# Dealing scan and ranking work by planned time in the seven-product projection loop, with GpSimd's passes cut in two

### Which function is being tuned?

```
h = rmsnorm(x, g_norm)                      # 1024 prompt tokens + 32 sample tokens, 2048 wide
z = h @ w_in                                # 2048 x 5712, split among the branches
score = sum_heads wi * relu(qi . ki)        # indexer: 16 heads, causal
idx = top_k(score, 256)                     # per query, 8 blocks of 128 queries
h_t = a * h_(t-1) + (bbar @ u)_t            # 32 groups x 64 complex states, over 1024 steps
y = Re(C h) + D u                           # then GELU and GLU
```

### What does the change do?

- The scan's turns start at chunk 16 rather than 15; the factors of the first batch are queued in chunk 15.
- `products`, `make` and `run_states` yield a planned time after each step, 1.25 us for most. A queue of such generators and the ranking's single steps (planned at 0.1 us + 0.15 us per 128 columns) are run by `background(us)` until the planned time is used up; scan work goes first. A slab has four such calls, of 17.4, 5.0, 2.6 and 9.2 us, ahead of C22, ahead of C11, ahead of the next slab's unit, and after it.
- The ranking starts in chunk 10: one step after every second head of the scores.
- At the first slab the last sums of the chunk loop, the size sum and the slab's scaling stand earlier in the queues of TensorE, ScalarE and VectorE, and the sums made on VectorE (`make_last`, `low_last`) are interleaved in groups of three.
- Each 128x1024 pass of GpSimd in the loop is two instructions over half the depth.
- Stores of ranked scores are tied to fixed slabs.

```diff
-START, PERIOD = 15, 7
+START, PERIOD = 16, 7
-RANK_BEFORE = [0, 3000, 0, 3000]
-RANK_FIRST = [7200, 7200, 2600, 7200, 7200, 1700, 6400]
-RANK_SECOND = [(2200, 3900), (2200, 3900), (0, 1300), (2200, 3900), (2200, 3900), (0, 900), (1800, 3400)]
+RANKS_FROM = 10
+STORE_RANKED = {1: 0, 5: 1, 8: 2, 10: 3, 12: 4}
+BACK = (17.4, 5.0, 2.6, 9.2)
...
-                    if (c, n, k) == (FIRST_S - 1, 2, 2):
+                    if (c, n, k) == (FIRST_S - 1, 1, 10):
                         sum_slab(0)
...
+                if c == FIRST_S - 1:
+                    high_sums(LATE_K - 2)
                 act.wait_ge(z_stored[sub], 16 * stores(c))
...
-                    if c >= SUMS_AT:
+                    if c < FIRST_S - 1:
                         high_sums(2 * (c - SUMS_AT))
-                    evac_z(c, 1, sub)
-                    if c >= SUMS_AT:
+                        evac_z(c, 1, sub)
                         high_sums(2 * (c - SUMS_AT) + 1)
-                    if c == FIRST_S - 1:
+                    else:
+                        high_sums(LATE_K - 1)
                         start_slab(0)
+                        evac_z(c, 1, sub)
                 evac_z(c, 2, sub)
...
+                if i == 0:
+                    for k in range(3):
+                        high_last(k)
                 if i:
                     finish(i - 1, "C21")
                     store_slab(i - 1, 1)
                 act.wait_ge(z_stored[0], 16 * stores(c))
                 evac_slab(i, "E1")
-                if i == 0:
-                    for k in range(4):
-                        high_last(k)
                 state_copy(c)
                 gelu(c)
                 high(i, "s1")
                 if i == 0:
-                    for k in range(4, LATE_K):
+                    for k in range(3, 6):
                         high_last(k)
...
                 evac_slab(i, "E6")
+                if i == 0:
+                    for k in range(6, LATE_K):
+                        high_last(k)
...
-                TT(w[:, 1, :, :], places(i)[x], w[:, 0, :, :], ALU.subtract).then_inc(w_split, 1)
+                TT(w[:, 1, 0:4, :], places(i)[x][:, 0:4, :], w[:, 0, 0:4, :], ALU.subtract)
+                TT(w[:, 1, 4:8, :], places(i)[x][:, 4:8, :], w[:, 0, 4:8, :], ALU.subtract).then_inc(w_split, 1)
...
-                TT(at[out], at[x], at[y], how).then_inc(s_made, 1)
+                TT(at[out][:, 0:4, :], at[x][:, 0:4, :], at[y][:, 0:4, :], how)
+                TT(at[out][:, 4:8, :], at[x][:, 4:8, :], at[y][:, 4:8, :], how).then_inc(s_made, 1)
...
+                    if c >= RANKS_FROM and h % 2:
+                        rank_step()
...
+            def background(us):
+
+                while us > 0:
+                    if states_work:
+                        cost = next(states_work[0], None)
+                        if cost is None:
+                            states_work.pop(0)
+                            continue
+                    else:
+                        cost = rank_step()
+                        if cost is None:
+                            return
+                    us -= cost
...
             for i in range(N_S):
                 c = FIRST_S + 2 * i
                 if i:
                     combine(i - 1, "C21")
+                states_work.append(of_states(c))
+                if i:
+                    background(BACK[0])
                 else:
-                    for k in range(LATE_K):
-                        make_last(k)
-                        if k:
-                            low_last(k - 1)
-                    low_last(LATE_K - 1)
-                work = of_states(c)
-                advance(work)
-                rank(budget())
+                    for ks in (range(3), range(3, 6), range(6, LATE_K)):
+                        for k in ks:
+                            low_last(k)
+                            if k + 3 < LATE_K:
+                                make_last(k + 3)
+                        background(2)
                 combine(i, "C22")
-                work = of_states(c + 1)
-                advance(work, 3)
-                rank(budget())
+                states_work.append(of_states(c + 1))
+                background(BACK[1])
                 combine(i, "C11")
-                advance(work, 1)
+                background(BACK[2])
                 if i + 1 < N_S:
                     set_slab_unit(i + 1)
-                advance(work)
-                rank(budget())
+                background(BACK[3])
             combine(N_S - 1, "C21")
-            rank(budget())
+            background(1000)
```

More of the change, by code:

```diff
@@ L106 @@
 RANKS = IDX_TILES[::-1]
[L109 to L133, removed]
 TWO_PI = 2 * np.pi
@@ L836, in _ @@
                 load_quarter(0, n)
+            of_turn(FIRST_S)
             sp.wait_ge(w_split, FIRST_S)
@@ L840, in _ @@
                 load_quarter(0, n)
-            for c in range(FIRST_S, FIRST_S + 3):
+            for c in (FIRST_S + 1, FIRST_S + 2):
                 of_turn(c)
@@ L860, in _ @@
                     load_ranked(1)
[L861 to L865, removed]
+                if i in STORE_RANKED:
+                    n = STORE_RANKED[i]
+                    store_ranked(n)
+                    if n + 2 < len(RANKS):
+                        load_ranked(n + 2)
             for n, (name, who) in enumerate((("out_ssm_re_p", 0), ("out_ssm_im_p", 0), ("out_ssm_re_s", 1), ("out_ssm_im_s", 1))):
@@ L875, in _ @@
             sp.wait_ge(out_stored, 4 * 16)
-            for n in range(len(RANKS)):
-                if RANKED_IN[n] + 1 >= N_S:
-                    store_ranked(n)
+            for n in range(len(STORE_RANKED), len(RANKS)):
+                store_ranked(n)
             sp.wait_ge(score_stored, stored_0 + 16 * (1 + len(RANKS)))
@@ L1705, in _, with rank_step @@
                     low_query(c, n)
+            rank_steps = 0
+            def rank_step():
+                nonlocal rank_steps
+                n, r = divmod(rank_steps, 2 * ROUNDS)
+                if n == len(RANKS):
+                    return None
+                if r == 0 and n:
+                    dve.wait_ge(score_loaded, loaded_0 + 16 * n)
+                sc = rank_place(n)
+                if r % 2 == 0:
+                    link(nc.vector.max(out=m8[:], in_=sc))
+                else:
+                    last = nc.vector.match_replace(out=sc, in_to_replace=m8[:], in_values=sc, imm_value=REPLACED)
+                    if r < 2 * ROUNDS - 1:
+                        link(last)
+                    else:
+                        last.then_inc(ranked, 1)
+                        dve.wait_ge(ranked, ranked_0 + n + 1)
+                rank_steps += 1
+                return 0.1 + 0.15 * (RANKS[n] + 1)
             for c in HOSTS:
@@ L1728, in _ @@
                     link(last)
[L1730 to L1748, removed]
+            STEP = 1.25
             def products(outr, outi, xr, xi, yr, yi, shape, sign=1):
@@ L1754, in products @@
                 TT(outr, xr, yr, ALU.mult)
+                yield STEP
                 TT(view(0), xi, yi, ALU.mult)
+                yield STEP
                 TT(outi, xi, yr, ALU.mult)
-                last = TT(view(1), xr, yi, ALU.mult)
-                yield last
+                yield STEP
+                link(TT(view(1), xr, yi, ALU.mult))
+                yield STEP
                 TT(outr, outr, view(0), ALU.subtract if sign > 0 else ALU.add)
-                yield TT(outi, outi, view(1), ALU.add if sign > 0 else ALU.subtract)
+                yield STEP
@@ L1762, in make @@
+                link(TT(outi, outi, view(1), ALU.add if sign > 0 else ALU.subtract))
+                yield STEP
             def make(t):
-                for last in products(w_stateT[:, 0], w_stateT[:, 1],
+                yield from products(w_stateT[:, 0], w_stateT[:, 1],
                                      *(bbar[:, r, tiles(t), :].unsqueeze(2).to_broadcast([P, PER, SPAN, GROUP]) for r in range(2)),
                                      *(back[:, r, tiles(t), :].unsqueeze(3).to_broadcast([P, PER, SPAN, GROUP]) for r in range(2)),
-                                     [P, PER, SPAN, GROUP]):
-                    link(last)
-                    yield
+                                     [P, PER, SPAN, GROUP])
@@ L1770, in make @@
                 out = [w_read[:, :, r, :].rearrange("p i (m c) -> p i m c", c=GROUP) for r in range(2)]
-                for last in products(*out,
+                yield from products(*out,
                                      *(cT[:, r, tiles(t), :].unsqueeze(2).to_broadcast([P, PER, POW, GROUP]) for r in range(2)),
                                      *(power[:, r, tiles(t), :].unsqueeze(3).to_broadcast([P, PER, POW, GROUP]) for r in range(2)),
-                                     [P, PER, POW, GROUP], sign=-1):
-                    link(last)
-                    yield
+                                     [P, PER, POW, GROUP], sign=-1)
```

(86 more changed lines are left out.)

### What does the profiler show before the change?

One profiled execution on the slowest core, in us unless ns is written; L12 is line 12 of the kernel. 1 busy time (PEld: TensorE's weight loads), 2 busy tenths in 40 slices (PEclk: granted clock), 3 DMA queues, 4 the chain that ended last, 5 costly groups with the idle time before them and its releaser, 6 DMA issues. The chain is left out here.

```text
span 1889.7 us, 30931 instructions
## 1 busy us (share of the span) xinstructions
PE 1744.6 (92%) x12231; PEld 1184.1 (63%) x12231; DVE 1108.7 (59%) x2013; ACT 914.5 (48%) x1556; POOL 595.0 (31%) x387
## 2 busy tenths in 40 slices
PE   6999999997967999797999996998999899999997
PEld 4565555555634666464666664674554578888886
DVE  6564145547477999899999860455553762222226
ACT  5564467664435555454554541554442864333431
POOL 3112211013564666464565562106401400000000
PEclk9999999998978999898999998999999899999999
DMA  9422211122202322332232234902332922222224
GB/s 356 151 90 73 67 45 47 56 69 92 60 29 77 91 77 71 92 85 80 80 105 76 81 91 166 359 1 57 76 81 57 316 69 68 91 69 69 69 91 185
DMA packets 194579, 187.44 MB, mean 99 GB/s; under 512 B 31298, under 2 KB 172514, under 8 KB 191554
## 3 DMA queue, kind: packets, MB, share of 16 engines
q1 hardware_dynamic: 174226, 144.75, 25.1%
q10 hardware_dynamic: 14640, 22.96, 3.3%
q0 software_dynamic: 5568, 17.72, 2.7%
HBM read 147.39 MB, written 38.00 MB: 98 GB/s over the span
## 5 line engine op out<-in xcount | busy, mean ns | idle before, releaser
L996 PE MATMUL ps<-h,w 128*128 128x352 f16 x2496 | 387.6, 318 | 17.8 <-POOL w L1477 17.8
L909 PE MATMUL ps<-h,w 128*128 128x352 f16 (+2 forms) x2352 | 379.1, 320 | 1.1 <-PEq L269 1.1
L996 PEld LDWEIGHTS ps<-h,w 128*128 128x128 f16 x2496 | 247.3, 100 | 152.0 <-POOL w L1477 18.9
L909 PEld LDWEIGHTS ps<-h,w 128*128 128x128 f16 (+1 forms) x2352 | 229.3, 100 | 142.3 <-issue 15.0
L3126 PE MATMUL ps<-w_f,m 128*128 128x256 f16 x2688 | 297.4, 273 | 3.0 <-DVE y_room L3201 3.0
L3126 PEld LDWEIGHTS ps<-w_f,m 128*128 128x128 f16 x2688 | 263.3, 98 | 35.6 <-issue 4.7
L1477 POOL TENSOR_TENSOR w<-wb,w 128x1024 f16<-128x1024 f32 x86 | 187.9, 2196 | 237.8 <-ACT w L1229 237.8
L1487 POOL TENSOR_TENSOR w<-wb,w 128x2048 f16<-128x2048 f32 x18 | 74.6, 4145 | 318.2 <-ACT w L1129 318.2
L1740 DVE MAX8 m<-score 128x8 f32<-128x1024 f32 (+5 forms) x192 | 171.3, 892 | 5.5
L1741 DVE MATCH_REPLACE8 score<-m,score 128x1024 f32<-128x1024 f32 (+5 forms) x192 | 168.1, 876 | 0.0
L3216 DVE SCALAR_TENSOR_TENSOR y_room<-ps,unit_f,x_f 128x256 f32<-128x256 f32 (+1 forms) x64 | 30.8, 483 | 220.3 <-PE ps L3126 189.7
(11 more groups left out here) (542 smaller groups left out, 2628.7 us busy)
## 6 DMA issues: line engine op xcount, KB each, us to landing
wb<-in_w_in_dram SPq DMA_DIRECT2D x44, 512.0 KB, 3.7
wb<-in_w_in_dram SPq DMA_DIRECT2D x18, 1024.0 KB, 5.1
z_scratch<-zst ACTq DMA_DIRECT2D x32, 528.0 KB, 2.7
score<-in_w_out_dram SPq DMA_DIRECT2D x7, 2048.0 KB, 11.9
y_room<-z_scratch SPq DMA_DIRECT2D x8, 1056.0 KB, 18.1
x_in<-in_x_prompt_dram SPq DMA_DIRECT2D x8, 1024.0 KB, 8.6
w_kv<-in_w_mem_kv_dram POOLq DMA_DIRECT2D x16, 512.0 KB, 7.1
x_f<-in_x_prompt_dram SPq DMA_DIRECT2D x8, 1024.0 KB, 5.3
```

What stands on the lines that cost most here:

```text
L909: last = nc.tensor.matmul(ps[0:m, n, 0:w], w16[:, b, pw_, k, 0:m], h16[:, ph, k, t0:t0 + w], start=(k == 0 and i == 0), stop=(k == KT - 1 ...
L996: last = nc.tensor.matmul(ps[:, bank, 0:WIDTH], w[:, high, k, :], right(low, k), start=(opens and k == 0 and n == 0), stop=(closes and k = ...
```

### What were the times without the change?

| what | value |
|---|---|
| median of 3 runs | 1898.51 us (1898.49 to 1899.49) |
| the profiled execution's own time | 1891.42 us |
| its span | 1889.7 us |
| TensorE matmul busy | 1744.6 us (92%) |
| VectorE busy | 1108.7 us (59%) |
| ScalarE busy | 914.5 us (48%) |
| GpSimd busy | 595.0 us (31%) |
| mean granted TensorE clock | 0.966 |
| MAX8 and MATCH_REPLACE8 on VectorE (L1740, L1741) | 171.3 us and 168.1 us |
| low parts on GpSimd (L1477), 128x1024, x86 | 187.9 us, 2196 ns each |

### What did the forecast say?

The prediction took TensorE to bound the stretch that the change touches. From 1898.5 us it took 56 for waits and 10 for slowed products and added 5 for early ranking: 1838 us, between 1816 and 1874.

### Faster or slower?

New time over old: 0.9751, so faster.

The kernel takes 1850.76 us (median of 4 runs, 1848.94 to 1854.89), against 1898.50 us before: 47.7 us less, a ratio of 0.9751 with a 95% interval of 0.9733 to 0.9769. The profiled execution took 1854.89 us, with a span of 1853.1 us.

The account below looks back on a forecast made before the run.

Parts of the forecast that it names:

- The four waits that it counted: TensorE's waits in the chunk and slab loops, 74.8 us in all, were to shrink by 56 us.
- Products slowed behind waits: After long waits 72 products took 13.78 instead of 10.90 us; four such stretches, 10 us, were to be mostly recovered.
- Small operations stand behind ranking rounds or scan steps: All four groups of TensorE's waits go back to VectorE's program order; moving the small operations forward shortens them.
- scan work has to be cut into steps: Scan work on VectorE is cut into steps and dealt out, 34.2 us planned per slab; short waits remain.
- The size sum's wait for C11: TensorE's five waits for the next slab's size sum, behind C11's combine on VectorE, fall from 34.2 to about 6 us.
- Splitting GpSimd's passes adds instruction overhead off the path: Splitting GpSimd's passes adds instruction overhead, but off the path; no time was charged for it.
- should shorten VectorE's delays: Splitting GpSimd's passes should shorten VectorE's delays; a scan step that meets GpSimd took 2.91 us.
- The wait ahead of the scan kernels: TensorE's wait before the first scan batch's kernels, for factors VectorE made late, falls from 9.9 to 0 us.
- The first slab's waits: TensorE's waits for GpSimd's low half of a11 and ScalarE's first-slab evacuation fall from 17.8 to 6 and 12.9 to 7 us.
- The charge for ranking in chunks 10 to 14: Ranking from chunk 10 puts 49 us of steps on a partly busy VectorE; 5 us charged for what it delays.

### Why was the prediction right?

The main cause is the sum of VectorE's work ahead of one small operation. In each slab TensorE's size sum for the next slab waits until VectorE has added the piece of the result named C11, and ranking rounds and steps of the state-space scan stand ahead of that in VectorE's order. The kernel before put ranking by fixed tables beside scan work whose length the tables did not fully allow for, so that in two slabs C11 came some 40 us after the start of the scan work (744.78 to 785.26 us, and 843.97 to 884.06) and TensorE stopped for 12.5 and 12.7 us; all such waits came to 34.2 us. The second of these slabs in the kernel before, from VectorE's timeline (scan work, ranking, C11) and then from TensorE's:

```profile
843.97 0.28 DVE L1808 COPY room<-ps 128x32 f32<-128x32 f32 x2
...
869.10 0.95 DVE L1740 MAX8 m<-score 128x8 f32<-128x768 f32 x1
...
884.06 0.58 DVE L1926 SCALAR_TENSOR_TENSOR zst<-ps,unit,zst 128x352 f32<-128x352 f32 x1
```

```profile
884.79 0.57 PE L989 MATMUL ps<-size,ones 128*128 128x8 f32 x2 [12.68 <-DVE zst L1926]
```

The change charges scan and ranking to one planned time per slab, and the waits for C11 came to 2.8 us. Two runs show it from either side. Taking the ranking out from ahead of C22 and C11 in three slabs of the kernel before, by its tables alone, brought 18.5 of the 47.7 us. Putting some 12 us of ranking back there in four slabs of a variant of the changed kernel, paid back by later slices, raised it from 1848.6 to 1901.8 us, above the kernel before. That is 13.3 us for each slab; the kernel before had two such slabs, for which the same price would be some 27 us (an estimate), so the 53 us show the mechanism and not its share of the gain.

The traces account for the forecast's sum as follows. The four waits that it counted, 74.8 us, fell to 17.5, which is 57.3 less where 56 were forecast, some better and some worse than forecast, so that the closeness of this total is in part luck. Products slowed behind waits, forecast at 10 us, gave 6.3 back (549.8 to 543.5 us). New waits took 19.4: 4.4 for the scores, forecast at 5, and 15.0 for GpSimd and ScalarE, which the forecast put at nothing. Together that is 44.2 us, and in the traces the next stage starts 42.4 us earlier.

Point by point, against the forecast of 1838 us and the measured 1850.8:

- "Small operations stand behind ranking rounds or scan steps" was right. That scan work has to be cut into steps was not: with the scan undivided, but charged to the following slices, the kernel took 1848.6 us. The budget mattered, not the cut.
- The size sum's wait for C11, forecast at 6 us, fell from 34.2 to 2.8. At the same instruction 6.8 us of waits for ScalarE's size sums appeared, so the term came to 9.6 us.
- "Splitting GpSimd's passes adds instruction overhead off the path" was the step that failed most. With whole passes the changed kernel takes 1840.5 us, so the split costs 10.3 us. A pass takes 2.244 us there and 2.525 us split, and once VectorE was punctual TensorE waited for GpSimd's low parts, 9.7 us in eleven waits; behind the first slab these were 6.8 us in ten, against 1.1 in three with whole passes. That the split "should shorten VectorE's delays" was right (VectorE was busy 1123.8 us with it and 1133.5 without), but C11 was punctual either way, so it bought nothing.
- The wait ahead of the scan kernels, forecast to go from 9.9 to 0, is still 6.3 us. The factors were finished only at 490.2 us, since their steps stand in VectorE's order behind low sums, which waited 10.5 and 10.8 us for ScalarE. A plan in busy time doesn't see such waits. These two terms, 16.6 us, are more than the 12.8 us by which the forecast was low; the waits at the first slab came out 4.6 us better than forecast. The second of the low sums' waits and the end of the factors, from VectorE's timeline in the changed kernel:

```profile
484.74 2.78 DVE L1883 TENSOR_TENSOR t_room<-score,t_room 128x352 f16<-128x352 f32 x3 [10.78 <-ACT t_room L1323]
...
490.12 0.06 DVE L1776 MEMSET room<- 128x4 f32 x1
```

- The first slab's waits, 17.3 and 12.9 us, were forecast at 6 and 7 and came to 3.0 and 5.4. Putting the whole order of the first slab back in the changed kernel cost only 6.6 us; the second wait returned in full (14.0 us), the first to 6.4. Restoring only the places of the size sum on TensorE, of the last high sums and the scaling on ScalarE, and of the unit on VectorE cost 2.4 us, within the scatter. In the kernel before, dropping the three ranking rounds ahead of the first slab's unit (its scale, set by VectorE) took 7.8 us off the first wait. What closed the rest of it, the scan's start one chunk later being the candidate, no run has put back.
- The charge for ranking in chunks 10 to 14, 5 us, was right: TensorE waited 4.4 us for the scores there. It bought room. Without the early ranking and with longer slices the kernel took 1857.7 us, 7 us more. In the kernel before with less ranking ahead of C11 and of the first unit, the ranking ended 9 us after TensorE's last product, and the next stage's weights came that much later; with the early ranking added this tail was gone.

The parts therefore don't add up one by one: undoing the cut, the early ranking or the first slab's order costs 7 us at most, ranking put back ahead of C11 costs some 13 us a slab. How the 29 us that the tables alone don't bring are shared among the first slab, the scan's later start, the later padding (two small writes of zeros in VectorE's order, which wait for stores of y) and finer slices stays partly open; the traces show 21.8 us of first-slab waits gone (30.2 to 8.4), and slower products that came with waits.

### What carries over to other kernels?

When background work shares an engine with small operations that the bounding engine needs, read how much time the bounding engine leaves between two of them, and charge all kinds of background work to that one budget. Whether a long task is cut matters less than whether what follows it is shortened. Don't split instructions on an engine that is next in line to bound: the waits that you remove elsewhere make it the one that is waited for.

### What did the runs show of the hardware?

A VectorE instruction with two inputs in SBUF was lengthened beside a GpSimd pass. One scan step of 128x512, beside whole passes and then alone, from VectorE's and then GpSimd's timeline with whole passes in the changed kernel:

```profile
760.99 2.50 DVE L1742 TENSOR_TENSOR room<-near_t,far_t 128x512 f32<-128x512 f32 x1
763.42 2.84 DVE L1744 TENSOR_TENSOR room<-near_t,far_t 128x512 f32<-128x512 f32 x1
766.18 2.84 DVE L1746 TENSOR_TENSOR room<-near_t,far_t 128x512 f32<-128x512 f32 x1
...
769.44 0.68 DVE L1748 TENSOR_TENSOR room<-near_t,far_t 128x512 f32<-128x512 f32 x1
```

```profile
763.02 2.68 POOL L1463 TENSOR_TENSOR wb<-wb 128x1024 f32<-128x1024 f32 x1
765.78 2.69 POOL L1463 TENSOR_TENSOR wb<-score,wb 128x1024 f32<-128x1024 f32 x1
```

The second and third steps end 0.56 and 0.55 us behind the passes beside them. With whole passes the longest of the scan's 104 such steps took 2.90 us and all of them 139.0; with halved passes in the same kernel the longest took 1.82 us and all of them 126.4. In exchange GpSimd was busy 633.2 us with halves and 595.1 without, and the kernel took 10.3 us longer with them. The scan's 16 steps with one input in PSUM took 0.69 us at most in these traces, and MAX8, which reads one tile, takes 1.03 to 1.10 us on 896 columns.

The Trainium skill, page "SBUF — State Buffer", section "Who interferes with whom", says that VectorE and GpSimd share a pair of ports under an exclusive lock, that a VectorE instruction with two SBUF inputs contends with a GpSimd instruction that reads SBUF, and that one with at most one SBUF input, outside VectorE's two-port modes, stays clear. The long steps, the steps with an input in PSUM and MAX8 agree. For the two-port modes the section says that whoever issues first holds the pair for the whole instruction. The rows above look the same for two SBUF inputs: each long step ends just behind a pass. By that rule halving should shorten the longest delay, and it did, from 2.90 to 1.82 us.

TensorE's granted clock was lower in stretches with long waits. The stretches in which each trace has its first slab, before and then after (columns: stretch, its length, busy time and count of TensorE, its weight loads, VectorE, ScalarE, GpSimd, then the granted clock, the DMA share and GB/s):

```profile
550.00:600.00 50.00, 32.63 (x211) 21.22 (x212) 32.39 (x44) 25.54 (x39) 27.47 (x12) 0.76 0.19 57
```

```profile
550.00:600.00 50.00, 41.80 (x273) 26.96 (x271) 47.50 (x68) 23.57 (x41) 30.20 (x24) 0.88 0.20 63
```

In the trace after, behind a wait of only 2.95 us, 15 products took 4.58 us at a granted clock of 0.50 (1.2 GHz), where they take 2.40 at 1.00 (2.4 GHz), so there the slower products cost 2.2 us, nearly as much as the wait. Not every wait of this length did so: behind one of 2.75 us, 35 us later, the granted clock was 1.00 and 72 products took 10.90 us.
